# A chunked scan in a decoder step: state products move to other PSUM banks, and the next chunk's keys are turned ahead of them

**Profiler page.** The page is one execution under the profiler, slowest core; times in us unless marked ns, Lnnn a source line. Parts: engine busy times, 40 slices in busy tenths (PEclk is TensorE's granted clock), DMA queues, the critical chain, the costliest instruction groups (busy, mean ns, idle before and its releaser), DMA issues. The chain is left out here.

```text
span 4056.0 us, 45227 instructions
## 1 busy us (share of the span) xinstructions
PE 3822.1 (94%) x16358; PEld 2904.6 (72%) x16358; DVE 2572.1 (63%) x5037; ACT 782.8 (19%) x1641; POOL 1626.3 (40%) x1942
## 2 busy tenths in 40 slices
PE   7999799999999997999999986999999999889997
PEld 6888578755556665888878875887555566578886
DVE  4744753489998874454557447435899978734545
ACT  1201510111115640000012025001111166300000
POOL 2432223423333355666434322333333343556662
PEclk9998899999999998999999988999999999999999
DMA  6977358978888999999769762788888899999995
GB/s 229 341 268 290 109 189 290 322 287 313 316 318 327 375 388 345 367 374 373 299 238 352 269 244 78 259 296 294 305 310 315 314 345 381 384 345 371 379 364 221
DMA packets 406352, 1235.63 MB, mean 305 GB/s; under 512 B 43936, under 2 KB 125952, under 8 KB 405488
## 3 DMA queue, kind: packets, MB, share of 16 engines
q0 software_dynamic: 205472, 703.21, 47.5%
q1 hardware_dynamic: 146736, 482.78, 32.5%
q10 hardware_dynamic: 53952, 47.19, 3.5%
HBM read 995.63 MB, written 237.39 MB: 304 GB/s over the span
## 5 line engine op out<-in xcount | busy, mean ns | idle before, releaser
L932 PE MATMUL PS<-hT,AR 128*128 128x392 f32 x4096 | 1364.3, 493 | 4.1 <-issue 4.1
L932 PEld LDWEIGHTS PS<-hT,AR 128*128 128x128 f32 x4096 | 774.0, 190 | 555.9 <-ACT AR L1181 4.5
L973 PE MATMUL PS<-AR 128*128 128x264 f32 x4096 | 923.4, 389 | 66.9 <-DVE AR L1686 59.6
L973 PEld LDWEIGHTS PS<-AR 128*128 128x128 f32 x4096 | 784.3, 192 | 205.9 <-issue 60.8
L696 PE MATMUL PS<-hT,ring 128*128 128x260 f32 x3840 | 858.9, 386 | 13.5 <-DVE hT L1269 10.2
L696 PEld LDWEIGHTS PS<-hT,ring 128*128 128x128 f32 x3840 | 735.1, 192 | 130.4 <-issue 11.8
L615 POOL DMA_INDIRECT AR<-v_tab,AR x312 | 352.5, 1130 | 585.7 <-DVE AR L1653 536.5
L1291 DVE STREAM_TRANSPOSE AR<-AR 128x1024 f32<-128x1024 f32 x228 | 279.0, 1237 | 414.5 <-DMA AR<-u_tab 285.4
L1653 DVE SCALAR_TENSOR_TENSOR AR<-AR 128x1024 f32<-128x1024 f32 x308 | 395.2, 1283 | 21.6 <-DMA AR<-v_tab,AR 3.9
L1686 DVE TENSOR_TENSOR AR<-AR 128x264 f32<-128x264 f32 x256 | 93.8, 428 | 482.4 <-DMA AR<-hidden 482.4
L615 POOL DMA_INDIRECT ring<-v_tab,AR x200 | 224.4, 1122 | 395.5 <-DVE AR L1653 368.7
(11 more groups left out here) (261 smaller groups left out, 3222.0 us busy)
## 6 DMA issues: line engine op xcount, KB each, us to landing
AR<-u_tab SPq DMA_DIRECT2D x64, 2048.0 KB, 12.8
AR<-v_tab SPq DMA_DIRECT2D x64, 2048.0 KB, 11.9
AR<-u_tab POOLq DMA_DIRECT2D x248, 512.0 KB, 6.7
u_rows<-AR POOLq DMA_DIRECT2D x448, 256.0 KB, 6.4
ring<-w SPq DMA_DIRECT2D x152, 512.0 KB, 6.5
hidden<-AR SPq DMA_DIRECT2D x64, 784.0 KB, 15.4
gates<-AR ACTq DMA_DIRECT2D x12, 2816.0 KB, 38.0
AR<-gates SPq DMA_DIRECT2D x64, 528.0 KB, 13.1
```

Of the source, the lines that this page charges most:

```text
L932: last = mm(PS[:, i % 4, 0:SIDE], U[j % 2][:, e, k, :], hT[:, k, T - SIDE:T], start=(k == 0), stop=(k == KT - 1))
L973: last = mm(PS[:, d, 0:DENSE], V[b][:, e, d * 128:(d + 1) * 128], W[b][:, e, :], start=(i == 0 and e == 0), stop=(i == NTG - 1 and e == TG ...
```

**Old kernel.**

| what | before |
|---|---|
| median of 3 runs | 4064.13 us (4060.08 to 4076.44) |
| the profiled execution | 4057.99 us, its span 4056.0 us |
| PE (TensorE matmul) busy | 3822.1 us, 94% |
| PEld (TensorE weight load) busy | 2904.6 us, 72% |
| DVE (VectorE) busy | 2572.1 us, 63% |
| ACT (ScalarE) busy | 782.8 us, 19% |
| POOL (GpSimd) busy | 1626.3 us, 40% |
| mean granted TensorE clock, share of full | 0.966 |

**Reference program.**

```python
def chunked_scan(q, k, v, log_a, s0):
    # S_t = exp(log_a_t) * S_{t-1} + k_t^T v_t,  y_t = q_t S_t, evaluated by chunks
    ...
    scores = jnp.einsum('bzign,bzjgn->bzijg', q, k)
    y_intra = jnp.einsum('bzijgr,bzjgrp->bzigrp', scores[..., None] * decay, v)
    to_end = jnp.exp(cum[:, :, -1:] - cum)
    chunk_states = jnp.einsum('bzjgn,bzjgrp->bzgrnp', k, v * to_end[..., None])
    chunk_decay = jnp.exp(cum[:, :, -1])

    def carry(s, inp):
        cs, cd = inp
        return s * cd[..., None, None] + cs, s

    s_final, s_in = lax.scan(carry, s0.astype(jnp.float32), ...)
    y_inter = jnp.einsum('bzign,bzgrnp->bzigrp', q, s_in) * jnp.exp(cum)[..., None]
    y = (y_intra + y_inter)...
```

**Modification.**

`turned_keys` of the next chunk is issued before `chunk_states` of this one, and `chunk_states` after all four parts of the SSD outputs instead of after the third. The state products go to banks 0, 1 and 6 (those of the turned inputs) instead of 3, 2 and 4, so they wait until VectorE has read the next chunk's turned inputs there. The wait for the updated states moves from `turned_keys` to `retention_outputs`. The RG-LRU gate products take banks 2 to 5 instead of 0, 1, 6 and 7. No arithmetic is changed.

```diff
                 def turned_inputs(c):
...
+                    if c > 1:
+                        pe.wait_ge(ck_S, 6 * (it - 1))
...
                 def turned_keys(c):
                     it = l * NCH + c
                     if c > 0:
-                        pe.wait_ge(ck_S, 6 * it)
+                        pe.wait_ge(ck_atok, 2 * it)
+                        pe.wait_ge(ck_k, it)
+                        pe.wait_ge(ck_sc, it)
+                        pe.wait_ge(ck_ye, 3 * (it - 1) + 1)
...
                 def retention_outputs(c):
                     pe.wait_ge(ck_atok, 2 * it + 2)
                     pe.wait_ge(ck_mr, 2 * it + 2)
+                    if c > 0:
+                        pe.wait_ge(ck_S, 6 * it)
...
                 def chunk_states(c):
-                    pe.wait_ge(ck_v, 2 * it + 2)
+                    pe.wait_ge(ck_v, 2 * it + (4 if c + 1 < NCH else 2))
+                    pe.wait_ge(ck_mr, 2 * it + (3 if c + 1 < NCH else 2))
                     pe.wait_ge(ck_k, it + 1)
-                    mm(PS[:, 3, :], btok[:, 0, :], vend[c % 2][:, 0:8, :], start=True, stop=True)
-                    pe.wait_ge(ck_sc, it + 1)
-                    mm(PS[:, 2, :], btok[:, 1, :], vend[c % 2][:, 8:16, :], start=True, stop=True)
-                    pe.wait_ge(ck_ye, 3 * it + 1)
+                    for g in range(2):
+                        mm(PS[:, g, :], btok[:, g, :], vend[c % 2][:, 8 * g:8 * g + 8, :], start=True, stop=True)
                     for h in range(H_RET):
-                        last = mm(PS[:, 4, h * CH:(h + 1) * CH], kend[:, h, :], vtok[:, h, :], start=True, stop=True)
+                        last = mm(PS[:, 6, h * CH:(h + 1) * CH], kend[:, h, :], vtok[:, h, :], start=True, stop=True)
                     last.then_inc(ck_st, 1)
...
                     outputs(c, 2)
-                    chunk_states(c)
                     outputs(c, 3)
                     if c + 1 < NCH:
                         turned_keys(c + 1)
+                    chunk_states(c)
...
-                        last = mm(PS[:, 6 * j + h, 0:HALF], blk[:, 4 * j + i, :], P[:, XR + i, hs(h)], start=True, stop=True)
+                        last = mm(PS[:, 2 + 2 * j + h, 0:HALF], blk[:, 4 * j + i, :], P[:, XR + i, hs(h)], start=True, stop=True)
...
-                    A(two(hT[:, 4 * j + i, :]), halves(6 * j), ACT.Sigmoid,
+                    A(two(hT[:, 4 * j + i, :]), halves(2 + 2 * j), ACT.Sigmoid,
...
-                           PS[:, 3 - g, :].rearrange("p (h q) -> p h q", q=P_SSD), ALU.add).then_inc(ck_S, 1)
+                           PS[:, g, :].rearrange("p (h q) -> p h q", q=P_SSD), ALU.add).then_inc(ck_S, 1)
                     for h in range(H_RET):
-                        stt(Sr[:, h, :], Sr[:, h, :], GAMMA_CH[h], PS[:, 4, h * CH:(h + 1) * CH], ALU.mult, ALU.add).then_inc(ck_S, 1)
+                        stt(Sr[:, h, :], Sr[:, h, :], GAMMA_CH[h], PS[:, 6, h * CH:(h + 1) * CH], ALU.mult, ALU.add).then_inc(ck_S, 1)
```

**After the run.** Change in run time: -0.33%.

The changed kernel takes 4050.74 us (median of 19 runs, 4038.32 to 4068.21) against 4062.64 us before (19 runs, 4057.29 to 4077.95). The ratio over all runs is 0.9967, 95% interval 0.9955 to 0.9979: 13.4 us less, 8.5 to 18.3 (the two medians alone differ by 11.9). The span of its profiled execution is 4048.2 us, with a mean granted TensorE clock of 0.971 instead of 0.966. (In the fifth slice of the page before, VectorE is 70% busy, not 40%.)

What follows compares the result with a forecast made beforehand. The prediction took the kernel to be serial between chunks, over VectorE's state update and TensorE's turned keys. Some 1.7 us gained in each of six transitions made 10 us, reaching the end nearly whole: 4054 us, range 4044 to 4066.

Steps and rivals of the forecast that it cites:

- The shorter chain: Between chunks: turned keys move into TensorE's idle time, no longer needing VectorE's update; some 1.7 us per transition, six 10 us.
- What bounds the kernel between chunks is a serial chain over VectorE's update and the turned keys: Six transitions: update releases TensorE, keys turn 3.3 us, then VectorE goes on; its 20.0 us of waits are about the most removable.
- Each transition gains 1.7 us, six gain 10: Chunk transitions: VectorE goes on at about 424.4 instead of 426.17, some 1.7 us each, six of them 10 us.
- 1.5 us behind VectorE's readiness: Each transition: state products end at about 422.2, VectorE is ready at 420.75 and waits 1.5 us, about 9 us in all.
- The keys cost 3.3 us on the path: Between chunks: TensorE turns the next keys for 3.3 us after the state update, while VectorE waits 3.35 us.
- TensorE's lower clock is a way to be slower: Changed pauses might leave TensorE at its lower clock; 4 us more per transition gives 4088 us; slower by over 0.5%: chance 0.03.
- In the last chunk nothing is won or lost: Last chunk of each layer: products end perhaps 0.5 us later, outputs a microsecond earlier; nothing counted.

**Why the time was forecast rightly and half of the mechanism was not.**

Two stretches of VectorE's work carry the account. A transition runs from the fourth mask of a chunk to the key scaling of the next, VectorE's first work on the turned keys; there are six in the two layers. The other stretch runs from that key scaling to the third mask.

In the changed kernel as it was traced, the main cause of the gain is TensorE's clock, which the forecast left out of its sum. The change cuts the pause of TensorE ahead of its next burst from 5.6 us or more to 2.3 us, and the matmuls behind it then run at 2.4 GHz for more or all of the time, where they ran mostly at 1.2 GHz. In the stretch from the key scaling to the third mask of chunks 2 to 4, the granted clock rose from 0.66 to 0.69 (five of six) to 0.76 or 1.00, and the six stretches fell from 51.14 to 40.60 us, the largest part of 16 us that the stage from the first key scaling to the norm gained in the traces. About 1.7 us of these 10.5 are the new order itself, in which the retention outputs start earlier (0.3 us in each of six, from 6.64 to 6.35 us at full clock); the other 8.8 us go with the clock. That the clock alone can do it was tried: the kernel before with nothing changed but 14 useless matmuls in each of these pauses took 4050.34 us against 4066.69, ratio 0.9956 (0.9942 to 0.9970), as much as the change brings (0.9967, 0.9955 to 0.9979).

The shorter chain can do it too, and that is what the forecast had counted. In the changed kernel with the retention outputs held back until VectorE's key scaling, the six stretches were at a granted clock of 0.63 to 0.79 and took 49.45 us, nearly as long as before. Yet the six transitions took 60.47 us instead of 71.93, the stage 211.78 us instead of 226.23, and its single run 4052.29 us. The two gains do not add up: with the new order and filled pauses together the kernel took 4050.12 us.

The same retention outputs take 0.63 us a pair in a chunk at the lower clock and 0.39 us in one at the higher. The Trainium skill, page "TensorE: Matmul & The Clock Gate", Part 1, puts it so: "the default state is throttled, and activity releases the throttle." The traces agree: with the 14 matmuls in each pause four of the six stretches had a granted clock of 1.00, against one at 0.99 of six without them.

**"What bounds the kernel between chunks is a serial chain over VectorE's update and the turned keys": right.** VectorE's wait of 20.0 us for the keys is gone; its key scaling now waits 1.4 us in all.

**"Each transition gains 1.7 us, six gain 10": right in the first transition of each layer, too large in the sum.** The forecast put the end of the products (the state products, now behind the keys) at 1.5 us behind VectorE's readiness; it was 1.3 to 1.5 us in five of six. The size was right, but in most transitions not for the reason given, that TensorE comes to the products late. In five of six TensorE stood idle for 0.83 to 2.42 us ahead of them: they now go to the banks of the turned inputs and wait until VectorE has read these. From there the products take longer (2.8 us) than what VectorE has left to do (1.8 us). The second transition of the changed kernel, products and what VectorE does beside them:

```profile
444.46 0.68 DVE L1460 TENSOR_TENSOR AR<-PS,C 128x512 f32<-128x512 f32 x1
...
445.24 1.95 PE L843 MATMUL PS<-AR 128*128 128x512 f32 x4 [0.83 <-DVE AR L1457]
445.65 1.22 DVE L1490 TENSOR_TENSOR AR<-AR 128x1024 f32<-128x1024 f32 x1
447.03 1.05 PE L845 MATMUL PS<-AR 128*128 128x128 f32 x8
448.19 1.28 DVE L1493 TENSOR_TENSOR AR<-AR,PS 128x512 f32<-128x512 f32 x2 [1.32 <-PE PS L845]
```

The first transitions went from 11.86 and 11.87 us to 10.18 and 10.04. The other four took 11.26, 11.85, 12.94 and 12.06, so all six gained 3.6 us. Two things took the rest. One is the row transposes that VectorE does in each chunk for PEER: each first waits until the row before has been stored. With faster chunks VectorE comes to some of them before that. Timeline of VectorE, changed kernel, second and third chunk:

```profile
433.11 1.24 DVE L1297 STREAM_TRANSPOSE hT<-AR 128x1024 f32<-128x1024 f32 x1
...
441.06 1.25 DVE L1297 STREAM_TRANSPOSE hT<-hT 128x1024 f32<-128x1024 f32 x1 [1.12 <-DMA u_rows<-hT]
...
462.93 1.25 DVE L1297 STREAM_TRANSPOSE hT<-hT 128x1024 f32<-128x1024 f32 x1 [1.71 <-DMA u_rows<-hT]
```

These waits were 0.67 us in all before and are 5.87 after. With the retention outputs held back in the changed kernel the stretches ahead got 8.9 us longer, these waits went to nothing, the transitions to 10.05 to 10.19 us, and the stage from first key scaling to last mask stayed the same (75.56 and 74.84 us, against 74.59 and 75.51). So here the faster stretches were paid for in the transitions, most of it at the stored rows. They are no fixed floor: where a transpose waited for a row, it started between 6.95 and 8.80 us after the transpose before it, over all the traces. The other is one transition of the second layer in which the products ran at the lower clock, behind a pause of 2.42 us: 3.23 us for the first four instead of 1.95, and VectorE waited 3.01 us.

```profile
2446.93 3.23 PE L843 MATMUL PS<-AR 128*128 128x512 f32 x4 [2.42 <-DVE AR L1457]
```

**"The keys cost 3.3 us on the path": true of the kernel before, but this was their price at the lower clock.** In that kernel they always ran behind a pause of 5.6 us or more, at 0.42 us a matmul. With the pause filled they ran fast from first to last in three transitions of six (0.27 us a matmul) and nearly so in a fourth, and these three took 10.37 us with the old order. At full clock the new order (10.04 to 10.19 us where nothing else is waited for) is thus worth 0.2 to 0.3 us a transition, and with the earlier start of the retention outputs (6.35 instead of 6.64 us) about 0.6 us a chunk. The place of the products alone, moved behind the last outputs with nothing else, brought 0.9975 (0.9965 to 0.9985), since it shortens the pause too, to 2.4 to 3.9 us in four of six.

**"TensorE's lower clock is a way to be slower": in the changed kernel it was the way to be faster.** The forecast saw that pauses and clock hang together and used it only against the change. The rows that would have shown it were in the trace of before: the same stretch took 6.64 us at a clock of 0.99 in one chunk and 8.7 to 9.1 us at 0.66 to 0.69 in the five others.

**"In the last chunk nothing is won or lost": nearly.** The products end late there, and VectorE waits 3.6 and 4.0 us for them, but in the kernel before the chain that the norm waits for goes over ScalarE's gates and TensorE's sums of squares and not over the states. In the changed kernel the two end together, in the first layer the sums at 510.83 us, ScalarE's square roots, which started late through the states, at 510.76. The stretch from the last mask to the norm's reciprocal fell from 31.2 to 30.1 us in both layers. More than all of it is the clock once more; TensorE's sums of squares, kernel before and changed kernel:

```profile
500.53 5.40 PE L878 MATMUL PS<-AR,C 128*128 128x512 f32 x8 [2.61 <-ACT AR L1144]
```

```profile
499.22 3.70 PE L884 MATMUL PS<-AR,C 128*128 128x512 f32 x8 [2.61 <-ACT AR L1150]
```

The same pause and the same eight matmuls: 1.7 us less, at a granted clock of 1.00 instead of 0.72. The gates ahead of them had run without a break in the changed kernel and with one of 1.61 us before. In both layers of all six traces it is so: the eight matmuls took 3.70 us in the four layers without a break among the gates, and 5.31 to 5.40 us in the eight with one, of 0.43 to 3.07 us. That this is the reason was not tried.

So 10 us were forecast and 13.4 came (8.5 to 18.3), and two errors made up for each other: the transitions gave 6 us less than forecast, the stretches behind them 10.5 us that were not in the sum. That they came so near to each other is luck. That they go against each other is not, as the run with the outputs held back shows: where the stretches stayed slow, the transitions gave 11.5 us.

What stays open: the traces of the kernel before, with and without filled pauses, lie 9.2 us apart in the stage and 8.9 in the whole span, its runs 12 to 24 us. The traced stage is 7 to 8 us shorter in the changed order than in the old one where both pauses are filled, which the times (4050.12 and 4050.34 us) neither confirm nor rule out. And why the gain of the clock and that of the shorter chain do not add up is shown only in part, by the waits for stored rows (5.6 to 5.9 us where the stretches are fast, none where they are slow).

**What to carry to other kernels.**

Where TensorE pauses for some microseconds between short bursts, price what follows the pause at both clocks before moving work around: a stretch that comes in two lengths in the same trace, with two granted clocks, tells how much the pause costs beyond itself. A handful of useless matmuls in the pause is a cheap test, and here it gave as much as the new order. The reverse test is as cheap: hold the changed kernel's burst back by one wait and see what the new order is worth without the clock. And look for what else runs at the pace of the loop, here a store that must land before the next transpose: it took back part of what the faster loop won.

**What the hardware showed beyond expectation.**

The length of a pause does not settle the clock behind it. After 5.6 us and more the next matmuls ran at the lower clock in all six transitions of the kernel before, but in one of them the retention outputs, 4 us after the pause, were fast. With only the place of the products changed, two pauses of 3.88 us came out differently: the first two matmuls behind one took 0.44 us, behind the other 0.69. After 2.33 us in the changed kernel the retention outputs began fast every time (0.46 to 0.54 us for the first pair) and stayed so in three of six chunks. After 3.25 us, with these outputs held back, they began fast in three transitions (in the first, 0.39 us a pair, and 0.64 a little over 1 us later) and slow in three. So in these traces the clock also fell or rose in the middle of a burst.
